# Gates first in the expert stream, the last downs in four pieces, final norm weights spread by TensorE

**Trace summary.** One profiled execution on the slowest core, in us unless ns is written; L12 is line 12 of the kernel. 1 busy time (PEld: TensorE's weight loads), 2 busy tenths in 40 slices (PEclk: granted clock), 3 DMA queues, 4 the chain that ended last, 5 costly groups with the idle time before them and its releaser, 6 DMA issues.

```text
span 656.7 us, 14323 instructions
## 1 busy us (share of the span) xinstructions
PE 601.6 (92%) x5931; PEld 505.6 (77%) x5931; DVE 326.4 (50%) x693; ACT 267.8 (41%) x598; POOL 55.2 (8%) x102
## 2 busy tenths in 40 slices
PE   8999999999999799999999999999999778686985
PEld 8999999989998788999899999997554533444551
DVE  5344467888877558465756389534122111110103
ACT  6245566777778545324533575423110010000103
POOL 8300011110000002100310030000000000000000
PEclk9899999999999899999999999999999988896989
DMA  9745443434335233222421169999999999999993
GB/s 289 242 146 179 151 144 99 138 119 135 122 126 191 66 129 130 66 66 65 130 66 66 65 225 347 420 422 416 421 421 419 421 422 423 422 422 421 421 405 129
DMA packets 68560, 156.04 MB, mean 238 GB/s; under 512 B 4818, under 2 KB 54116, under 8 KB 56596
## 3 DMA queue, kind: packets, MB, share of 16 engines
q1 hardware_dynamic: 67136, 154.89, 62.7%
q0 software_dynamic: 176, 0.17, 0.2%
q10 hardware_dynamic: 1188, 0.12, 0.2%
HBM read 154.12 MB, written 1.05 MB: 236 GB/s over the span
## 4 chain that ended last, share of the span: by engine, by line
PE 67%; DMA 8%; DVE 8%; SPq 7%; ACT 6%; issue 3%; ACTq 0%; DVEq 0%
PE bank L861 33%; DMA arena<-in_expert_w_gate_dram 8%; PE bank L1272 7%; SPq L526 7%; PE bank L1048 5%; PE bank L846 3%; PE bank L1297 2%; PE bank L1253 2%; PE bank L1026 2%; PE bank L1308 2%; DVE ring_lo L341 1%; PE bank L929 1%; ACT w_hi L336 1%; DVE arena L1921 1%; ACT arena L1572 1%
## 5 line engine op out<-in xcount | busy, mean ns | idle before, releaser
L861 PE MATMUL bank<-uT_hi,w_hi 128*128 128x272 f32 (+1 forms) x568 | 169.5, 298 | 3.4 <-ACT arena L1441 3.4
L861 PE MATMUL bank<-uT_hi,ring_lo 128*128 128x272 f32 (+1 forms) x568 | 163.4, 288 | 0.0
L861 PE MATMUL bank<-uT_lo,w_hi 128*128 128x272 f32 (+1 forms) x568 | 163.3, 288 | 0.0
L341 DVE TENSOR_TENSOR ring_lo<-arena,w_hi 128x1024 fp32r<-128x1024 f32 x88 | 107.6, 1225 | 49.0 <-ACT w_hi L336 48.8
L861 PEld LDWEIGHTS bank<-uT_hi,w_hi 128*128 128x128 f32 x568 | 108.6, 191 | 6.2 <-ACT w_hi L336 3.9
L861 PEld LDWEIGHTS bank<-uT_lo,w_hi 128*128 128x128 f32 x568 | 108.7, 191 | 0.2 <-issue 0.2
L861 PEld LDWEIGHTS bank<-uT_hi,ring_lo 128*128 128x128 f32 x568 | 108.6, 191 | 0.0
L336 ACT ACTIVATE w_hi<-arena 128x1024 fp32r<-128x1024 f32 x88 | 92.0, 1051 | 0.9 <-DMA arena<-in_w_in_dram 0.9
L1272 PE MATMUL bank<-arena 128*32 128x256 f32 x1024 | 67.6, 423 | 20.9 <-DMA arena<-in_expert_w_gate_dram 20.9
L1272 PEld LDWEIGHTS bank<-arena 128*32 128x32 f32 x1024 | 35.5, 121 | 47.8 <-issue 26.9
L1921 DVE SCALAR_TENSOR_TENSOR arena<-arena 128x272 f32<-128x272 f32 x72 | 35.9, 498 | 12.3 <-ACT arena L1434 11.6
(11 more groups left out here) (368 smaller groups left out, 1011.7 us busy)
## 6 DMA issues: line engine op xcount, KB each, us to landing
arena<-in_w_in_dram SPq DMA_DIRECT2D x36, 1024.0 KB, 5.2
arena<-in_expert_w_gate_dram SPq DMA_DIRECT2D x32, 1024.0 KB, 24.9
arena<-in_expert_w_up_dram SPq DMA_DIRECT2D x32, 1024.0 KB, 21.8
arena<-in_expert_w_down_dram SPq DMA_DIRECT2D x29, 1024.0 KB, 22.0
arena<-in_w_branch_attn_dram SPq DMA_DIRECT2D x4, 1024.0 KB, 5.2
arena<-in_w_branch_dn_dram SPq DMA_DIRECT2D x4, 1024.0 KB, 5.1
arena<-in_w_out_dram SPq DMA_DIRECT2D x4, 1024.0 KB, 8.3
arena<-in_expert_w_down_dram SPq DMA_DIRECT2D x6, 512.0 KB, 18.3
```

The lines of the kernel that those rows point to most:

```text
L341: nc.vector.tensor_tensor(low_of(SPLIT[q]), src, w_hi[HI_OF[q]].bitcast(F32), ALU.subtract).then_inc(w_lo_ready, 1)
L861: last = pe.matmul(ps[:, 0:b.shape[2]], a[:, c, :], b[:, c, :], start=(c == 0 and i == 0), stop=(c == NC - 1 and i == 2))
```

**Old kernel.**

| | us |
|---|---|
| median of 3 runs | 659.19 |
| the profiled execution, its own time | 658.39 |
| its span in the trace | 656.7 |
| TensorE busy in the span | 601.6 |
| mean granted TensorE clock | 0.968 |

**Task.**

```python
def hierarchical_moe(x, ...):                    # x: 256 tokens x 1024
    ...                                          # top-1 of 4 groups, then top-2 of its 8 experts
    combine = jnp.sum(one_hot(expert_ids, 32) * weights[..., None], axis=1)
    for e in range(32):
        h = silu(xt @ w_gate[e]) * (xt @ w_up[e])
        y = y + combine[:, e:e + 1] * (h @ w_down[e])
...
h = h + hierarchical_moe(rms_norm(h, norm2_w), ...)
return rms_norm(h, final_norm_w)[:, 16:]
```

**Modification.** Slots are fetched in the order 0, 2, 4, 6, 1, 3, 5 instead of 0 to 6. The right halves of the last three downs come as two transfers each, one per half of their 256 rows, and TensorE adds the left half back between the two. The final norm's weights are read once, as 128x8, and spread to all partitions: VectorE lays them out on the diagonal, TensorE multiplies by ones in two products of 512 columns ahead of the last gates, and VectorE copies these out. The last batch now waits for the whole gathered input before its first gate, and has 16 more unread products between its gates and its ups. VectorE reads the overflow flag ahead of the last batch's picking instead of behind its last copy.

```diff
+GATES_FIRST = (0, 2, 4, 6, 1, 3, 5)
...
+            sp.dma_start(fnorm_pc, final_norm_w.rearrange("(p c) -> p c", c=NC)).then_inc(h_in, 16)
...
             def load_batch(first_expert, odd, used):
...
-                for s in range(NC - 1):
+                for s in GATES_FIRST:
                     load_unit(first_expert + EPB, not odd, s)
...
             def load_last(first_expert):
                 sp.wait_ge(up_used, N_BATCH - 1)
                 load_unit(first_expert, True, NC - 1)
-                sp.dma_start(fnorm_b, final_norm_w.unsqueeze(0).broadcast_to([P, D])).then_inc(h_in, 16)
                 load_unit(first_expert, True, NC)
-                for half in range(2):
-                    cols = slice(half * 512, (half + 1) * 512)
+                for e in range(1, EPB):
+                    sp.dma_start(down_of(e, True)[:, :, 0:512], w_down_c[:, first_expert + e, :, 0:512]).then_inc(twin_in[NC + e], 16)
+                sp.wait_ge(down_used, 2 * (N_BATCH - 1))
+                for fc in range(2):
                     for e in range(1, EPB):
-                        sp.dma_start(down_of(e, True)[:, :, cols],
-                                     w_down_c[:, first_expert + e, :, cols]).then_inc(last_in if half else twin_in[NC + e], 16)
+                        sp.dma_start(down_of(e, True)[:, fc, 512:D], w_down_c[:, first_expert + e, fc, 512:D]).then_inc(last_in if fc else slot_in[NC + e], 16)
...
                 if last_one:
-                    for _ in range(16):
-                        pe.matmul(bank[5][:, 0:P], ident, ident, start=True, stop=True)
+                    keep_clock(bank[5], 16)
+                    pe.wait_ge(pick_made, N_BATCH + 1)
+                    for half in range(2):
+                        last = pe.matmul(bank[4 + half][:, :], ones, fnorm_b[:, half * 512:(half + 1) * 512], start=True, stop=True)
+                    last.then_inc(gathered, 1)
                 pe.wait_ge(xg_a, b + 1)
                 for m, used in enumerate((gate_used, up_used)):
+                    if last_one and m == 1:
+                        keep_clock(bank[7], 16)
                     for s in range(m, NC, 2):
                         wait_weights(pair, odd, s)
+                    if last_one and m == 0:
+                        pe.wait_ge(xg_d, N_BATCH)
...
                 for half in range(2):
-                    if last_one and half:
-                        combine_part(b, 0, 0)
-                        pe.wait_ge(last_in, 16 * (EPB - 1))
                     for fc in range(2):
+                        if last_one and half:
+                            if fc:
+                                combine_part(b, 0, 0)
+                                pe.wait_ge(last_in, 16 * (EPB - 1))
+                            else:
+                                for e in range(1, EPB):
+                                    pe.wait_ge(slot_in[NC + e], 16 * (N_BATCH // 2) + 16)
...
-            def after_pick(b):
+            def after_pick(b, last_one=False):
...
                 dve.wait_ge(gathered, b * 3 + 3)
+                if last_one:
+                    dve.wait_ge(gathered, b * 3 + 4)
+                    for half in range(2):
+                        dve.tensor_copy(fnorm_b[:, half * 512:(half + 1) * 512], bank[4 + half][:, :])
                 tt(xg[:, 4:8, :], bank[7][:, :]..., norm2_pc[:, 4:8]..., ALU.mult).then_inc(xg_d, 1)
...
-            with dve.Fori(1, N_BATCH) as b:
+            with dve.Fori(1, N_BATCH - 1) as b:
                 make_pick(b)
                 after_pick(b)
-
+            make_pick(N_BATCH - 1)
+            dve.wait_ge(h_in, 16 * (TT + 1))
+            dve.wait_ge(up_used, N_BATCH - 1)
+            tt(fnorm_b.rearrange("p (i c) -> p i c", c=NC), ident.unsqueeze(2).broadcast_to([P, P, NC]),
+               fnorm_pc.unsqueeze(1).broadcast_to([P, P, NC]), ALU.mult).then_inc(pick_made, 1)
             beyond = dve.value_load(ovi[0:1, 0:1], min_val=0, max_val=2 * SEQ)
+            after_pick(N_BATCH - 1, True)
```

More of the change, by code:

```diff
@@ L155, in hybrid_block @@
         ssq, rstd = new(4), new(4)
+        fnorm_pc = new(NC)
         top[0] = -(-top[0] // 8) * 8
@@ L2230, in after_pick @@
                 dve.wait_ge(gathered, b * 3 + 3)
+                if last_one:
+                    dve.wait_ge(gathered, b * 3 + 4)
+                    for half in range(2):
+                        dve.tensor_copy(fnorm_b[:, half * 512:(half + 1) * 512], bank[4 + half][:, :])
                 tt(xg[:, 4:8, :], bank[7][:, :].rearrange("p (c i) -> p c i", i=P),
                    norm2_pc[:, 4:8].unsqueeze(2).broadcast_to([P, 4, P]), ALU.mult).then_inc(xg_d, 1)
-                dve.wait_ge(gathered, b * 3 + 4)
+                dve.wait_ge(gathered, b * 3 + 4 + last_one)
                 dve.tensor_copy(pickT, bank[5][:, 0:2 * P].rearrange("p (t i) -> p t i", t=TT))
@@ L2283, in _ @@
             dve.wait_ge(ssq3_ready, 1)
-            dve.wait_ge(h_in, 16 * (TT + 1))
+            dve.wait_ge(xg_d, N_BATCH)
             mark(weigh(0, 0))
```

**Estimate beforehand.** The weight stream was taken to pace the expert batches, TensorE's own chain the last batch's end. Serial work outweighed the saved wait and low clock: about 2.0 us slower, plus half of up to 1.7, forecast 661.8 us, range 660.2 to 663.6.

**After the run.** The edit cost 0.57% of the run time.

The changed kernel takes 662.17 us (median of 8 runs, 660.47 to 665.9); the kernel before took 658.83 us in the same series (8 runs, 656.41 to 659.32). The ratio is 1.0057, 95% interval 1.0029 to 1.0085: slower, by 0.6%. The profiled execution took 662.59 us, with a span of 660.8 us; it lies 4.2 us above the profiled execution of the kernel before (658.39 us), while the medians lie 3.3 us apart.

A forecast was written before the change was run, and what follows sets the result against it.

The forecast's parts named there:

- Gates first brings no other weight forward, and its gain is only the wait ahead of the last gates: Weight stream: only the last gates land earlier, by about 7.5 us; gain is the 2.98 us wait and low clock behind it.
- The strongest rival: Ups ending earlier let the seventh batch's downs land some 3 us sooner: about 658 us; chance of faster 0.10.
- Spreading the norm's weights starts the last gates 0.9 us later: Ahead of the last gates: two products, two copies and the gathered input's second half in series; gates start near 632.0.
- The gates then run at the full clock, 3.66 us, and end 0.8 us earlier: Last batch's gates: 3.66 us warm instead of 5.32, ending near 635.6, 0.8 us earlier than before.
- The unread products ahead of the ups cost their full time, since the last up has landed: Last batch, between gates and ups: 16 unread products cost 3.7 us; the ups end about 2.85 us later.
- Adding the left half back between the right half's blocks hides 0.72 us: Last downs: adding the left half back between the right half's two row blocks hides a 0.72 us wait.
- The flag read early saves 0.15 us: End of the kernel: reading the flag early saves perhaps 0.15 us.
- The seventh batch's downs may run at the low clock, up to 1.7 us, counted half: Earlier batches: idle time moves ahead of ups and downs; low-clock downs would cost up to 1.7 us more, half counted.
- The shorter stream gains nothing: Weight stream: 0.5 MB less to fetch gains nothing, since TensorE is behind it.

**Why the prediction was right, and where a step was off.**

The prediction was 661.8 us, slower, by work put in series on TensorE's chain; measured were 662.17 us against 658.83, ratio 1.0057 (1.0029 to 1.0085). **The main cause of the loss is the work that the change sets into the last batch's chain between its gather and its ups: the norm's weights spread by TensorE and VectorE ahead of the first gate, and 16 unread products ahead of the first up.** With the spreading undone alone (and with it the wait for the whole gathered input ahead of the first gate) the kernel took 657.68 us, with the unread products taken out alone 659.69, with both 657.13; the kernel before took 658.54 in that series. The spreading is the larger part: undone, it alone brings the time back to that of the kernel before (ratio 0.9993, 0.9975 to 1.001).

- *Gates first brings no other weight forward, and its gain is only the wait ahead of the last gates.* Held. That wait was 2.98 us on a DMA; after, it is 2.14 us on VectorE. With the old order put back the gates still waited for VectorE, and the kernel took 660.52 us, not more than 662.17. The strongest rival, that the seventh batch's downs start some 3 us sooner, fell: counted from the last router products, ahead of the experts, they started after 174.2 us instead of 174.9, and in the six traced kernels after 174.2 to 175.0, with gates first or without.
- *Spreading the norm's weights starts the last gates 0.9 us later.* Held: from the gather's start to the first gate 11.17 us instead of 10.29.
- *The gates then run at the full clock, 3.66 us, and end 0.8 us earlier.* This step failed. In the traced execution they took 5.35 us at a granted clock of 0.68 (5.32 before), though only 2.14 us of idle time stood ahead of them, behind some 18 us without a pause. The term was mis-sized by 1.7 us; what the other executions had there isn't on record. The clock was no fixed price either: without the unread products the same gates behind the same 2.14 us took 3.66 us. Of the slow products at a kernel's start the Trainium skill, in "TensorE: Matmul & The Clock Gate", Part 1, "What's actually happening", says that their number varies between runs of the same kernel ("it's run-variable"). Here the like is seen behind a pause inside a kernel: 5.35 us in the changed kernel, 3.66 us in the one without the later unread products, which is the same up to this point.
- *The unread products ahead of the ups cost their full time, since the last up has landed.* Held in the traces: 3.57 us in the chain. By the medians, taking them out gave 2.5 us, and 0.55 us, within the noise, where the spreading was undone too; that kernel's trace then waits for its downs. Nor did they buy clock: without them the ups took 3.66 us, as with them, and so did the ups of the kernel before, right behind gates of 5.32 us.
- *Adding the left half back between the right half's blocks hides 0.72 us.* Held by the trace, no run undid it: from the first up to the last add-backs 0.78 us less.
- *The flag read early saves 0.15 us.* The trace agrees in the computing part, 0.22 us less from the last add-backs to VectorE's last result (5.43 to 5.21 us). But the stores behind it ended 0.67 us later after that result, 4.36 us instead of 3.69, so the tail grew by 0.45 us. The prediction had no term for this.
- *The seventh batch's downs may run at the low clock, up to 1.7 us, counted half.* They did, 5.34 us at a granted clock of 0.68 against 3.64, so the whole of it should have been counted for this execution. But they started 1.74 us earlier, so the last gather started at 620.78 us instead of 620.83. About 1.0 us of that lead was there before the experts began (the last router products started at 437.76 instead of 438.80 us), where the change has no part.
- *The shorter stream gains nothing.* Held: with the 0.5 MB put back into the stream, and the spreading gone, the kernel was 4.5 us faster, not slower.

So the direction and the mechanism were right, and the size came out near in part by luck. In the trace the gates took 1.7 us more than was counted, the slow downs 0.85 us more and the stores 0.67 us more; against these stood the 1.74 us by which the seventh batch's downs started earlier. Nor do the prediction's own terms give its number exactly: 2.0 us and half of 1.7, on 659.19, make 662.0 us and not 661.8.

Undoing both additions brings the kernel only back to the one before (ratio 0.9996, 0.9973 to 1.002). In its trace the last batch waits 3.16 us for its downs, so there the stream is the next limit, and the 1.98 us that it is faster from the last gather on are lost again ahead of it, 1.54 of them in slow downs of the seventh batch.

**What to carry to other kernels.**

When a wait on memory is taken away at the end of a stream, ask what else is in the queue behind it, and put nothing into the room that does not end inside it: 2.98 us of wait were filled here with about 3.9 us of spreading and 3.6 us of unread products. Half a megabyte in a full stream cost nothing that the time shows here (657.68 us with it against 658.54 before), where TensorE ended behind the stream; the same weights spread by TensorE and VectorE stood in the chain in full. Unread products with every operand of the next step there were plain work, 3.57 us for sixteen; what such products are worth inside a wait no run here shows.

**What the runs showed of the hardware.**

The granted clock after a short idle stretch was not a matter of that stretch alone: 2.14 us of idle time behind the same instructions left the gates at 5.35 us in two kernels (the changed one, and the one with the old fetch order) and at 3.66 us in a third (without the unread products ahead of the ups). Elsewhere in the six traces, too, pauses of 2.1 to 3.3 us went both ways: behind 2.44 us the downs took 5.34 us, behind 2.60 us 3.64; behind 3.29 us the ups took 3.66 us. The stage tables of the changed kernel and of the one without the unread products, over the gates, with the clock in the third figure from the end; two rows split the slow gates:

```profile
631.90:637.30 5.40, 5.35 (x65) 3.37 (x66) 0.00 (x0) 0.00 (x0) 0.00 (x0) 0.68 1.03 386
631.95:633.30 1.35, 1.35 (x24) 0.94 (x28) 0.00 (x0) 0.00 (x0) 0.00 (x0) 0.95 1.00 387
633.30:636.00 2.70, 2.70 (x32) 1.76 (x28) 0.00 (x0) 0.00 (x0) 0.00 (x0) 0.50 1.05 388
```

```profile
634.10:637.80 3.70, 3.62 (x65) 2.42 (x65) 0.00 (x0) 0.00 (x0) 0.00 (x0) 1.00 1.04 386
```

The 0.68 is a mean of the two levels, 1.2 and 2.4 GHz, over the stretch. The clock fell while the gates ran and not during the pause: it was 1.00 in the pause, 0.95 over the gates' first 1.35 us and 0.50, the lower level, over the next 2.7. What differed ahead of them in the third kernel was the seventh batch's downs, slower (6.59 us) and later; whether that decides was not tried.

The time from issue to landing of the two output stores was 2.7 to 3.9 us in the three profiled kernels that read the norm's weights as 128x8, and 2.7 to 3.2 us in the three that read them to all partitions. The view of the output's transfers, of the changed kernel and of the one with the weights read by DMA:

```profile
DMA to landing us min/median/max: 2.7/3.3/3.9
```

```profile
DMA to landing us min/median/max: 2.7/2.8/2.9
```

The difference goes with that part of the change in all six traces, one of each kernel; its cause was not looked for in any run.
